# Warm-up products, early gate and up weights, and a third buffer for turned gate-up values in a two-block transformer kernel

**Trace summary.** How to read it: one execution, slowest core, us unless ns; L and a number is a source line. 1 busy time by engine, 2 the same in 40 slices (tenths; PEclk the granted TensorE clock), 3 DMA queues, 4 the chain that set the end, 5 groups by cost and what they waited for, 6 DMA issues and landing times.

```text
span 2213.7 us, 33878 instructions
## 1 busy us (share of the span) xinstructions
PE 2145.5 (97%) x14809; PEld 1317.0 (59%) x14810; DVE 853.4 (39%) x1400; ACT 379.9 (17%) x812; POOL 92.6 (4%) x106
## 2 busy tenths in 40 slices
PE   8999999999999999999998999999999999999997
PEld 6667687888677765678887533444444444344432
DVE  2667386621344444367777511112211121111113
ACT  1001200240111122344333110001100110000000
POOL 1000000000000011122121000000000000000000
PEclk9999999999999999999999899999999999999999
DMA  8697766244535460000012699999999999999996
GB/s 302 217 317 238 264 237 209 86 143 153 199 115 171 155 226 10 3 3 3 23 51 98 266 383 426 424 427 425 425 425 427 425 425 423 419 423 426 426 426 268
DMA packets 153876, 581.61 MB, mean 263 GB/s; under 512 B 9556, under 2 KB 108700, under 8 KB 120704
## 3 DMA queue, kind: packets, MB, share of 16 engines
q1 hardware_dynamic: 149744, 564.70, 64.9%
q0 software_dynamic: 3568, 12.72, 1.7%
q10 hardware_dynamic: 416, 2.01, 0.3%
HBM read 578.32 MB, written 3.43 MB: 263 GB/s over the span
## 4 chain that ended last, share of the span: by engine, by line
PE 90%; DVE 5%; DMA 2%; issue 1%; ACT 1%; SPq 1%; DVEq 0%
PE ps L2876 23%; PE ps L728 11%; PE ps L2884 10%; PE ps L919 8%; PE ps L796 7%; PE ps L1636 4%; PE ps L2855 3%; PE ps L2917 3%; PE ps L1079 2%; PE ps L1012 2%; PE ps L1965 2%; PE ps L1985 2%; PE ps L2067 1%; PE ps L1253 1%; DMA arena<-in_w 1%; PE ps L1982 1%
## 5 line engine op out<-in xcount | busy, mean ns | idle before, releaser
L2876 PE MATMUL ps<-ring,const 128*64 128x512 f32 (+1 forms) x1536 | 473.9, 596 | 0.0
L2876 PEld LDWEIGHTS ps<-ring,const 128*64 128x64 f32 (+1 forms) x1536 | 160.6, 144 | 304.8 <-issue 304.5
L2876 PE MATMUL ps<-arena,const 128*64 128x512 f32 (+1 forms) x512 | 225.7, 593 | 0.0
L3115 DVE TENSOR_SCALAR arena<-ps 128x1024 f32<-128x1024 f32 x18 | 22.0, 1225 | 469.3 <-PE ps L2876 469.3
L2884 PE MATMUL ps<-ring,const 128*64 128x512 f32 (+1 forms) x768 | 190.4, 594 | 1.0 <-DMA ring<-in_w 1.0
L728 PE MATMUL ps<-ring,arena 128*128 128x256 f32 x800 | 185.0, 382 | 4.6 <-DMA ring<-in_ffn_w_down 4.4
L919 PE MATMUL ps<-arena,ring 128*128 128x256 f32 x800 | 173.0, 379 | 0.0
L728 PEld LDWEIGHTS ps<-ring,arena 128*128 128x128 f32 x800 | 151.2, 191 | 26.4 <-issue 4.4
L919 PEld LDWEIGHTS ps<-arena,ring 128*128 128x128 f32 x800 | 152.0, 190 | 20.9
L796 PE MATMUL ps<-ring,arena 128*128 128x512 f32 x352 | 154.7, 592 | 0.0
L2884 PEld LDWEIGHTS ps<-ring,const 128*64 128x64 f32 (+1 forms) x768 | 65.6, 143 | 112.4 <-issue 110.9
(11 more groups left out here) (517 smaller groups left out, 2604.0 us busy)
## 6 DMA issues: line engine op xcount, KB each, us to landing
ring<-in_w SPq DMA_DIRECT2D x96, 2048.0 KB, 19.4
ring<-in_w SPq DMA_DIRECT2D x96, 1024.0 KB, 17.2
arena<-in_w SPq DMA_DIRECT2D x32, 2048.0 KB, 20.1
ring<-in_w_in SPq DMA_DIRECT2D x26, 1536.0 KB, 7.3
arena<-in_w SPq DMA_DIRECT2D x32, 1024.0 KB, 19.2
ring<-in_w_ada SPq DMA_DIRECT2D x16, 1536.0 KB, 7.7
ring<-in_ffn_w_gate SPq DMA_DIRECT2D x44, 512.0 KB, 4.9
ring<-in_ffn_w_up SPq DMA_DIRECT2D x44, 512.0 KB, 6.1
```

Of the source, the lines that this page charges most:

```text
L2876: ins = pe.matmul(ps[a * n:(a + 1) * n, q, :], xsT[:, k, a * n:(a + 1) * n], chunk(chunks[a])[:, q * 512:(q + 1) * 512], start=False, stop ...
```

**Starting point.**

| what | value |
|---|---|
| time, median of 3 | 2217.12 us (2217.07 to 2219.19) |
| the profiled execution: time / span | 2215.6 / 2213.7 us |
| TensorE busy | 2145.5 us, 97% of the span |
| VectorE busy | 853.4 us, 39% |
| granted TensorE clock, 0 to 25 us / 25 to 45 us | 0.93 / 1.00 |
| bytes moved, 0 to 25 us / 25 to 45 us / 45 to 70 us | 323 / 322 / 132 GB/s |
| f1, first product to last | about 11.6 to 242 us |

**Computes.**

```python
def swiglu(x, w_gate, w_up, w_down):
    return (jax.nn.silu(x @ w_gate) * (x @ w_up)) @ w_down
...
        f = swiglu(rms_norm(h, ffn1_norm_pre[l]), ffn1_w_gate[l], ffn1_w_up[l], ffn1_w_down[l])
        h = h + 0.5 * rms_norm(f, ffn1_norm_post[l])

        u = rms_norm(h, mix_norm_pre[l])
        proj = u @ w_in[l]
```

**Modification.** Ten products that nobody reads are put behind the first turns. In f1 the opening chunk does both token tiles with the first slot before it needs the second. The down weights of slots 0 to 3 are sent behind the gate and up weights of slots 0 to 3, with a semaphore of their own. Chunk 1 of f1 is no longer plain. `hidT` has three buffers, and in both networks the tile-1 half of the down product of chunk 8 is moved, with that of chunk 9, behind the last turn; a slot's `w_used` is raised by its tile-1 half. `FC` is 11, `ORDER` is unchanged.

```diff
--- before.py
+++ after.py
@@ -48,7 +48,8 @@
 
 
 FC = FT // 2
-PLAIN = {"f1": 2, "f2": 1}
+PLAIN = {"f1": 1, "f2": 1}
+DOWN_LATER = 4
 REC_BEFORE = 18
 ADA = 16
 ADA_LATE = 6
@@ -123,6 +124,7 @@
     return i - ADA_LATE + 1 if i >= ADA_LATE else ADA - ADA_LATE + 2 * (i + 1)
 
 
+UNREAD = 10
 IN2_TILES = (3, 3, 3, 3, 2, 2, 2, 2)
 
 
@@ -380,7 +382,7 @@
 
         uT, post, first, base, up1, up0, hid0, xn, diag = area(
             arena, [[P, KD, S], [P, D], [P, S], [P, S], [P, S], [P, S], [P, S], [P, TT, D], [P, TT, P]], 0, AW)
-        hidT, hid1 = area(arena, [[P, 2, 2 * S], [P, S]], 7168, 8448)
+        hidT, hid1 = area(arena, [[P, 3, 2 * S], [P, S]], 7168, 8960)
         hids = (hid0, hid1)
         unread = [area(arena, [[P, 512]], lo)[0] for lo in (3840, 6656, 4352)]
         mixes, sums = {}, {}
@@ -411,7 +413,7 @@
         hT2, = area(arena, [[P, KD, 2 * S]], 9216)
         ln0g, ln0b = area(arena, [[P, D], [P, D]], 6400)
         ctxt = xn
-        gate8, = area(arena, [[KD, 2, P]], 8448, 9216)
+        gate8, = area(arena, [[KD, 2, P]], 8960, 9216)
         w2d, a2i, g2g, w0b, a0b, kkb, kab, gngb, gnbb, rkb, modT, cmu, shifted, fold, fold1, fold_pairs = area(
             arena, [[P, RW], [P, RW], [P, 2, RW], [P, 2, RW], [P, 2, RW], [P, RW], [P, RW], [P, RW], [P, RW],
                     [P, 2, RW], [P, 48, 2], [P, 3, 16], [P, 2, 2 * S], [P, 2, 2, 8], [P, 2, 8], [P, 2, 8]], 13312, AW)
@@ -468,6 +470,7 @@
                     (s[:, 0:1024].rearrange("p (k n) -> p k n", k=4), x[f + "_w_gate"][0, rows_, cut].rearrange("(k p) n -> p k n", p=P)),
                     (s[:, 1024:2048].rearrange("p (k n) -> p k n", k=4), x[f + "_w_up"][0, rows_, cut].rearrange("(k p) n -> p k n", p=P)),
                     (s[:, 2048:3072], x[f + "_w_down"][0, j * P:(j + 1) * P, :])]
+        down_later = [loads[ffn_slot("f1", j)].pop() for j in range(DOWN_LATER)]
 
         def wide(n, w, c0, width, kt):
             s = slot(n)[:, 0:kt * width].rearrange("p (k n) -> p k n", k=kt)
@@ -511,6 +514,9 @@
                     e.wait_ge(*at("w_used", n - RING + 1))
             for dst, src in loads[n]:
                 e.dma_start(dst, src).then_inc(sems(f"w_landed{n % RING}"), 16)
+            if n == DOWN_LATER - 1:
+                for dst, src in down_later:
+                    e.dma_start(dst, src).then_inc(sems("down_in"), 16)
 
 
         PRES = ["f1", "mix", "f2"]
@@ -732,18 +738,24 @@
         def ffn_up_opening_pe(pe, tag):
 
             gate_lo, up_lo, gate_hi, up_hi = weights(tag, 0)
+
+            def first_rows():
+                pe.wait_ge(*at("uT", nth(PRES, tag, 3, 3)))
+                ffn_product(pe, 1, 0, tokens_of(1, 0), gate_lo, True)
+                ffn_product(pe, 1, 1, tokens_of(1, 0), up_lo, False)
             pe.wait_ge(*at("uT", nth(PRES, tag, 3, 2)))
             landed(pe, ffn_slot(tag, 0))
             ffn_product(pe, 0, 0, tokens_of(0, 0), gate_lo, True)
             ffn_product(pe, 0, 1, tokens_of(0, 0), up_lo, False)
             if tag == "f2":
                 raw_turn_pe(pe, tag, 1)
+            else:
+                first_rows()
             landed(pe, ffn_slot(tag, 1))
             ffn_product(pe, 0, 0, tokens_of(0, 1), gate_hi, False)
             ffn_product(pe, 0, 1, tokens_of(0, 1), up_hi, False).then_inc(*up("ffn_pe"))
-            pe.wait_ge(*at("uT", nth(PRES, tag, 3, 3)))
-            ffn_product(pe, 1, 0, tokens_of(1, 0), gate_lo, True)
-            ffn_product(pe, 1, 1, tokens_of(1, 0), up_lo, False)
+            if tag == "f2":
+                first_rows()
             last_quarter(pe, tag)
             ffn_product(pe, 1, 0, tokens_of(1, 1), gate_hi, False)
             ffn_product(pe, 1, 1, tokens_of(1, 1), up_hi, False).then_inc(*up("ffn_pe"))
@@ -789,11 +801,13 @@
 
         def ffn_down_pe(pe, tag, c, tiles=(0, 1), parts=(0, 1)):
             ffn_wait(pe, "ffn_act", tag, c, "hidT")
+            if tag == "f1" and 2 * c < DOWN_LATER:
+                pe.wait_ge(*at("down_in", 16 * DOWN_LATER))
             for f in range(2):
                 s = slot(ffn_slot(tag, 2 * c + f))
                 for tt in tiles:
                     for nh in parts:
-                        ins = pe.matmul(ps[:, 4 + 2 * tt + nh, :], hidT[:, c % 2, f * S + tt * P:f * S + (tt + 1) * P],
+                        ins = pe.matmul(ps[:, 4 + 2 * tt + nh, :], hidT[:, c % 3, f * S + tt * P:f * S + (tt + 1) * P],
                                         s[:, 2048 + nh * 512:2048 + (nh + 1) * 512], start=(c == 0 and f == 0), stop=(c == FC - 1 and f == 1))
                 if tiles[-1] == 1 and parts[-1] == 1:
                     ins.then_inc(*up("w_used"))
@@ -806,16 +820,17 @@
                     ffn_up_opening_pe(pe, tag)
                 else:
                     (ffn_up_plain_pe if c < PLAIN[tag] else ffn_up_pe)(pe, tag, c)
-                if c == FC - 1:
+                if c >= FC - 2:
                     ffn_down_pe(pe, tag, c - 1, (0,))
                 elif c:
                     ffn_down_pe(pe, tag, c - 1)
                 beside(c)
                 ffn_turn_pe(pe, tag, c)
-            ffn_down_pe(pe, tag, FC - 2, (1,), (0,))
+            ffn_down_pe(pe, tag, FC - 3, (1,), (0,))
             ffn_down_pe(pe, tag, FC - 1, (0,)).then_inc(*up("post_y"))
-            ffn_down_pe(pe, tag, FC - 2, (1,), (1,))
-            ffn_down_pe(pe, tag, FC - 1, (1,))
+            ffn_down_pe(pe, tag, FC - 3, (1,), (1,))
+            for c in (FC - 2, FC - 1):
+                ffn_down_pe(pe, tag, c, (1,))
 
         factors = [stat[:, 54 + tt:55 + tt] for tt in range(TT)]
 
@@ -837,7 +852,7 @@
                     a.activation(hid1, hid1, ACT.Silu, scale=factors[1]).then_inc(*up("ffn_act"))
                 beside(c)
                 ffn_wait(a, "ffn_pe", tag, c, "turned")
-                a.activation(hidT[:, c % 2, :], ps[:, 1, :], ACT.Copy).then_inc(*up("ffn_act"))
+                a.activation(hidT[:, c % 3, :], ps[:, 1, :], ACT.Copy).then_inc(*up("ffn_act"))
 
         def ffn_sums_dve(d, tag):
 
@@ -3363,6 +3378,8 @@
             setup_pe(pe)
             for tt in range(TT):
                 raw_turn_pe(pe, "f1", tt)
+            for _ in range(UNREAD):
+                pe.matmul(ps[:, 6, 0:P], ident, ident, start=True, stop=True)
             ffn_pe(pe, "f1", lambda c: setup_end_pe(pe) if c == 1 else bias_pe(pe, c - 2))
             pe.wait_ge(*at("const_rest", 16))
             qkv_pe(pe)
```

**Predicted.** The prediction took TensorE to bound the first feed-forward network except at its two ends. From 2217.1 us it subtracted 4.6 for the opening and added 9.4 for the other end: 2221.9 us, range 2218.8 to 2225.0.

**Outcome.** New time over old: 1.0036, so close to no change.

| | before | after |
|---|---|---|
| median (lowest to highest) of 6 runs each | 2218.15 us (2216.29 to 2220.41) | 2226.77 us (2222.66 to 2228.41) |
| ratio after / before, 95% interval | | 1.0036 (1.0025 to 1.0047) |
| the profiled execution: time / span | 2215.6 / 2213.7 us | 2226.34 / 2224.3 us |
| TensorE busy | 2145.5 us | 2145.9 us |
| granted clock, 0 to 25 us / 25 to 45 us | 0.93 / 1.00 | 1.00 / 1.00 |

The ratio is 8.0 us of 2218 (5.5 to 10.4). TensorE does the same work; it waits longer.

What follows compares the result with a forecast made beforehand.

Steps and rivals of the forecast that it cites:

- The main cause: End of the first feed-forward network: the slot for w_ada's last piece comes free near 234.5 us, formerly near 212.
- this delay: In front of the mixer: the norm's chain to the mixer's first turn ends near 254 us, 9.4 us later.
- Its links: Before the mixer: tail begins 228.3, slot free 234.5, piece lands 241.5, VectorE's work on it ends 247.7, chain near 254 us.
- The gain of the opening: Start of the first network: no weight waits, higher clock, 8 fewer instructions in chunk 1; first turn near 26.9, gaining 4.6 us.
- The step that failed: First network: TensorE bounds it except at its ends, so the tail begins near 228.3 us; no cost counted in chunk 9.
- having tile 0 done 3.4 us earlier buys nothing: Before the mixer: token tile 0 finishing 3.4 us earlier gains nothing, since the norm's chain also waits for tile 1.
- for the second the forecast counted no cost either: Second feed-forward network: no such w_ada piece stands there, so its tail stays as it is.

**Why the prediction was right in its direction and too small in its size.**

The forecast was 2221.9 us, 4.8 us slower, in a range up to 2225.0; measured were 2226.77 us, by the ratio of 1.0036 (1.0025 to 1.0047) 8.0 us slower.

**The main cause was named rightly.** The main cause of the slower time is one wait of TensorE in front of the mixer, which grew from 2.71 to 11.78 us. Keeping the second token tile's half of chunk 8's down product until behind the last turn of the first feed-forward network keeps its ring slot in use; the last piece of `w_ada` (another weight of the model, on which VectorE works beside the network), eight places behind in the order of transfers, is sent at 232.70 us instead of 212.07; VectorE, in its program order, idles 15.32 us for it and works 6.1 us on it before it starts the norm that TensorE waits for. With that one VectorE call moved behind the norm, and everything else of the change kept, the wait is 2.71 us again and the ratio to the kernel before falls from 1.0036 to 0.9992 (0.9981 to 1.0004), by 9.8 us.

The forecast put this delay at 9.4 us (its own terms give 9.2: the norm ready at 254.0 instead of 244.88); the wait grew by 9.07. Its links held one by one: from the start of the tail (the products behind the last turn) to the sending of the piece 6.2 us forecast and 6.2 measured, to the landing 7.0 and 7.1, for VectorE's work 6.2 and 6.1, from there to the mixer's first turn 6.3 and 6.2.

**The gain of the opening was sized nearly right.** Forecast 4.6 us, from waits that go, a higher clock and a mixed chunk 1. In the trace it is 4.0 us at the first down product (the turn comes at 27.46 us, not at the forecast 26.9: VectorE's mixing starts at 21.75 us, with the weights' landing put near 21, and the gated values queue behind it). With the opening half alone (the products that nobody reads, the early gate and up weights, the mixed chunk 1) the kernel took 2211.02 us, a ratio of 0.998 (0.9971 to 0.999), 4.4 us less than before.

**The step that failed: taking work out of chunk 9 was priced at nothing.** The forecast took it that TensorE bounds the first network except at its two ends, so that the tail would start a full 3.4 us earlier (at 228.3 us, in the times of the kernel before, instead of 231.70) for the work that left chunk 9. It looked at the moved down product only where it went. That having tile 0 done 3.4 us earlier buys nothing held; but the product also leaves a place, in both networks, and for the second the forecast counted no cost either. In chunk 9 it ran on TensorE while VectorE mixed chunk 10's weights and worked on a piece of `w_ada`. With 3.4 us less cover, chunk 10 of the first network waits 0.96 us for the mixed weights and 0.99 us for the next value, and loses 2.50 us in all, so that the tail starts at 226.50 us: 5.2 earlier than before, of which 4.26 are the opening's lead and only 0.9 are left of the 3.4; the second network waits 0.95 us for its mixed weights and loses 1.18 us. Those 3.7 us, added to the forecast's 4.8, make 8.5, near the 8.0 measured. With the VectorE call moved behind the norm, and the long wait gone, the same two waits (0.95 and 0.99 us) stay, and the lead over the kernel before still falls by 2.5 us in chunk 10. No run takes these waits out alone, so what they cost in the time is read from the traces.

Three rows of the kernel before would have shown it:

```profile
138.11 5.41 PE L728 MATMUL ps<-arena 128*128 128x256 f32 x16 [2.91 <-DVE arena L868]
...
213.88 1.23 DVE L868 TENSOR_TENSOR arena<-ring,arena 128x1024 f32<-128x1024 f32 x1
...
217.47 3.62 PE L728 MATMUL ps<-arena 128*128 128x256 f32 x16
```

VectorE's last mixing step for chunk 10 ends at 215.1 us, and TensorE wants the mixed weights at 217.47: 2.4 us of room, less than the 3.4 us of work that was taken away. And in the middle of the first network TensorE already waited 2.91 us for the mixing of another chunk, which VectorE had begun late, at 133.18 us: TensorE did not bound it there either.

**Of the loss, the moved product is all.** Put alone into the kernel before, it made it slower by the ratio 1.0079 (1.0062 to 1.0096), with the same 11.78 us in front of the mixer and the same two waits in chunk 10. That is 17.5 us, more than the 12.4 us that the whole change's 8.0 and the opening's gain of 4.4 make; the intervals allow the difference only just, and whether it is real stays open.

**A term of mine after the result fell too.** In the profiled execution the 16 instructions behind the mixer's first turn took 7.66 us instead of 5.43, and I took these 2.2 us for a price of the long gap. With the moved product alone and the same gap of 11.78 us they took 5.43 us; with the opening half alone and a gap of 2.70 us, 7.82. Filling the gap with products that nobody reads saved 4.0 us up to the mixer's second turn in its profile, but the ratio went only from 1.0036 (1.0025 to 1.0047) to 1.0035 (1.0021 to 1.0049), no gain that can be told from the noise.

**What to carry to other kernels.**

Work that is moved has two ends: see what it held (here a ring slot, and so the transfer eight places behind), and what it covered at its old place (here VectorE's mixing). On an engine that works in program order, side work that waits for a transfer holds up all that stands behind it, urgent or not; put it behind the urgent chain wherever the transfer may come late. Finishing a tile earlier brought nothing here, where the chain behind it also takes in the other tile.

**What the runs showed of the hardware that I had not expected.**

How long TensorE stays at the lower clock behind an idle stretch differed between kernels with the same gap, one profile of each. Behind gaps of 2.70 or 2.71 us the next 16 and 16 instructions took 3.65 and 5.43 us (before), 3.60 and 5.43 (VectorE's piece behind the norm), but 2.53 and 7.82 (the opening alone); behind 11.78 us, 3.75 and 7.66 (the whole change) or 3.75 and 5.43 (the moved product alone). With the gap filled they took 2.05 and 5.43. The granted clock from 235 to 275 us was, in the same order, 0.96, 0.96, 0.91, 0.79, 0.87 and 1.00. From 250 to 260 us it was 0.50 in the changed kernel, the lower of the two levels, and 1.00 with the gap filled. The Trainium skill, "TensorE: Matmul & The Clock Gate", section "What's actually happening", gives an idle array 1.2 GHz and a busy one 2.4 GHz; the granted 0.50 and 1.00 agree with two such levels. At the opening, a gap of 2.46 us left the next eight instructions at 1.89 us in the changed kernel (granted clock 1.00 from 25 to 45 us), and one of 3.77 us put them at 3.29 with the opening alone (0.91).

Executions of one kernel differ in clock too: of the 20 runs of the kernel before, the six with a mean granted clock of 0.989 took 2214.2 to 2222.2 us, the nine with 0.992 or more 2211.7 to 2216.4. In which stretch they differ is not recorded. A single profile may therefore carry some 2 us at such a place that another execution need not show.
